# Narrower splits of the down units, first scale and shift in quarters, head copies ahead of the maxima

## The diff under test

Four things are edited. The splits of the down units cover only the columns that the unit fills (1536 or 1280 of 2048). The scale and the shift transfers are issued as four transfers each, with a semaphore for each quarter, and TensorE waits per quarter. Of the eight squares, two stay where they were and six come behind the first norm's scaled inputs; the first cast comes behind the copy of the scale rows, the second behind the shift columns. In the attention of D steps, the copy of the head output comes right after the weights instead of between the two maxima.

```diff
--- before.py
+++ after.py
@@ -214,7 +214,8 @@
     start_in = sem("start_in")
     x_in = sem("x_in")
     raw_in = [sem("raw_in0"), sem("raw_in1")]
-    head_in = [sem("scale_in"), sem("shift_in")]
+
+    head_in = [[sem(f"{name}_in{q}") for q in range(4)] for name in ("scale", "shift")]
     head_mm, head_turn = sem("head_mm"), sem("head_turn")
     mrow_ok = [sem("mrow_ok_act"), sem("mrow_ok_dve")]
     mod_in = [sem("mod_in0"), sem("mod_in1")]
@@ -281,6 +282,10 @@
         base = unit_base[f"ffn{f}"]
         return ((0, base, FIRST_PAIRS, 0), (1, base + 12, 4, 0), (2, base + 20, SECOND_PAIRS, FIRST_PAIRS),
                 (3, base + 30, 4, 0))
+
+    def down_width(part):
+
+        return HALF_TILES[part // 2] // 2 * PAIR
 
     def input_split(engine, r, k=DT - 1):
 
@@ -951,14 +956,10 @@
                 heads_out(n - 2)
                 heads_out(n - 1)
             weights_of(n)
-
-            late = SEQ[n][0] == "D"
-            if 2 <= n < NS - 1 and not late:
+            if 2 <= n < NS - 1:
                 heads_out(n - 2)
             if n + 1 < NS:
                 maximum(2 * n + 2)
-                if n >= 2 and late:
-                    heads_out(n - 2)
                 maximum(2 * n + 3)
         gate_of(5, 1.0, rb)
         heads_out(NS - 1)
@@ -2255,7 +2256,8 @@
         sp.dma_start(brows[:, 0, :], mb[0:P, :]).then_inc(start_in, 16)
         sp.dma_start(brows[0:MOD_ROWS - P, 1, :], mb[P:MOD_ROWS, :]).then_inc(start_in, 16)
         sp.dma_start(rot[:], a["rope_rotations"]).then_inc(start_in, 16)
-        sp.dma_start(mscale[:], mod_w[:, :, 0, D:2 * D]).then_inc(head_in[0], 16)
+        for q in range(4):
+            sp.dma_start(mscale[:, 2 * q:2 * q + 2], mod_w[:, 2 * q:2 * q + 2, 0, D:2 * D]).then_inc(head_in[0][q], 16)
 
         def ffn_src(f, part, i, s):
             if part in (0, 2):
@@ -2280,7 +2282,9 @@
                             dst = raw[:, slot, 0:kt * PAIR].rearrange("p (k c) -> p k c", c=PAIR)
                             load_unit(i * 2 + (base + s), slot, dst, ffn_src(f, part, i, s))
                             if isinstance(i, int) and base + i + s == 0:
-                                sp.dma_start(mshift[:], mod_w[:, :, 0, 0:D]).then_inc(head_in[1], 16)
+                                for q in range(4):
+                                    sp.dma_start(mshift[:, 2 * q:2 * q + 2],
+                                                 mod_w[:, 2 * q:2 * q + 2, 0, 0:D]).then_inc(head_in[1][q], 16)
                         for s in range(2):
                             if 2 * lo < mods:
                                 q = q0 + s
@@ -2338,12 +2342,12 @@
                                 pattern=[[-1, P]], channel_multiplier=1).then_inc(const_ok, 1)
         nc.gpsimd.memset(one, 1.0).then_inc(const_ok, 1)
 
-        def split_lo(n, slot):
+        def split_lo(n, slot, width=UNIT):
 
 
             pool.wait_ge(w_hi, n + 1)
-            for c in range(0, UNIT, UNIT // 4):
-                piece = slice(c, c + UNIT // 4)
+            for c in range(0, width, UNIT // 4):
+                piece = slice(c, min(c + UNIT // 4, width))
                 ins = nc.gpsimd.tensor_tensor(wl[:, slot, piece], raw[:, slot, piece], wh[:, slot, piece].bitcast(F32), ALU.subtract)
             ins.then_inc(w_lo, 1)
 
@@ -2364,10 +2368,13 @@
                             nc.gpsimd.tensor_tensor(tile_of(al, i * 2 + m), af[:, m, SH:WID],
                                                     tile_of(ah, i * 2 + m).bitcast(F32), ALU.subtract).then_inc(a_lo, 1)
                 else:
-                    n = count - 1 if part == 3 else count
+                    n = count - 1
                     with pool.Fori(0, n) as i:
-                        split_lo(i * 2 + (base + 2), base % 2)
-                        split_lo(i * 2 + (base + 3), (base + 1) % 2)
+                        split_lo(i * 2 + (base + 2), base % 2, down_width(part))
+                        split_lo(i * 2 + (base + 3), (base + 1) % 2, down_width(part))
+                    if part == 1:
+                        split_lo(n * 2 + (base + 2), base % 2)
+                        split_lo(n * 2 + (base + 3), (base + 1) % 2)
                     if part == 3 and not last:
                         split_lo(n * 2 + (base + 2), base % 2)
                         next_low(norm_of[f"ffn{f}"] + 1)
@@ -2388,11 +2395,11 @@
     def _(act):
         st = Steps(act, act_steps)
 
-        def split(n0, i=0):
+        def split(n0, i=0, width=UNIT):
 
             slot = n0 % 2
             act.wait_ge(raw_in[slot], (i * 16) + (n0 // 2 * 16 + 16))
-            nc.scalar.copy(wh[:, slot], raw[:, slot]).then_inc(w_hi, 1)
+            nc.scalar.copy(wh[:, slot, 0:width], raw[:, slot, 0:width]).then_inc(w_hi, 1)
 
         def root(r):
 
@@ -2466,17 +2473,17 @@
                     if part == 3:
                         z_shift_high(r + 1)
 
-                    def pair(i, more):
-                        if more:
+                    def pair(i, width):
+                        if width:
                             act.wait_ge(w_used, i + (used_base[f, part] + 1))
-                            split(base + 2, i)
+                            split(base + 2, i, width)
                         if part == 3:
                             if last:
                                 res_squares(r + 1, i, 0, res_base[f, part] + 1)
                             z_high(r + 1, i, 0, res_base[f, part] + 1)
-                        if more:
+                        if width:
                             act.wait_ge(down_mm[1], i + (res_base[f, part] + 1))
-                            split(base + 3, i)
+                            split(base + 3, i, width)
                         if part == 3:
                             if last:
                                 res_squares(r + 1, i, 1, res_base[f, part] + 1)
@@ -2485,12 +2492,13 @@
                                 for m in range(2):
                                     res_squares(r + 1, i, m, res_base[f, part] + 1)
                     cut = last and part == 3
-                    with act.Fori(0, count - 1 if cut else count) as i:
-                        pair(i, True)
+                    with act.Fori(0, count - 1) as i:
+                        pair(i, down_width(part))
                     if cut:
 
                         nc.scalar.activation(idle, one, ACT.Ln)
-                        pair(count - 1, False)
+
+                    pair(count - 1, 0 if cut else UNIT)
 
 
         act.dma_start(xin[:, 0:4, :], a["x_sample"].rearrange("b (t p) d -> p (b t) d", p=P)).then_inc(x_in, 16)
@@ -2508,17 +2516,22 @@
                            banks[g % 6].rearrange("p (k t) -> p k t", k=4)).then_inc(turn_act, 1)
         act.wait_ge(turn_act, 5)
         act.wait_ge(turn_dve, 3 + 5)
-        for k in range(DT):
+        def square(k):
             if k >= 2:
                 act.wait_ge(ssum_ok, k - 1)
             nc.scalar.activation(sg[:, k % 2, SH:WID], x[:, k], ACT.Square).then_inc(sq_ok, 1)
+
+        for k in range(2):
+            square(k)
+        head_rows(act, nc.scalar.copy, 0, 0)
         split(0)
-        head_rows(act, nc.scalar.copy, 0, 0)
         for k in range(DT):
             z_high(0, k // 2, k % 2, 0)
-        split(1)
         head_rows(act, nc.scalar.copy, 0, 1)
         z_shift_high(0)
+        split(1)
+        for k in range(2, DT):
+            square(k)
         for name in phases:
             if name.startswith("ffn"):
                 ffn(int(name[3]))
@@ -2732,11 +2745,15 @@
                 else:
                     st.mark(ins)
 
-        for k in range(DT):
+        def add_square(k):
             dve.wait_ge(sq_ok, k + 1)
             if k:
                 dve.wait_ge(ssum_ok, k)
             nc.vector.tensor_tensor(ssum, ssum, sg[:, k % 2, SH:WID], ALU.add).then_inc(ssum_ok, 1)
+
+
+        for k in range(2):
+            add_square(k)
         head_rows(dve, nc.vector.tensor_copy, 1, 0)
         head_mod(0)
         st.wait()
@@ -2899,8 +2918,9 @@
         pe.wait_ge(turn_dve, 3 + 5)
         pe.wait_ge(turn_act, 5)
         for b, w in enumerate((mscale, mshift)):
-            pe.wait_ge(head_in[b], 16)
             for k in range(DT):
+                if k % 2 == 0:
+                    pe.wait_ge(head_in[b][k // 2], 16)
                 for g in range(4):
                     ins = nc.tensor.matmul((psG, psU)[b][32 * g:32 * g + 2, 0, 0:2 * P], cs[:, k], w[:, k, g * 2 * P:(g + 1) * 2 * P],
                                            start=k == 0, stop=k == DT - 1)
```

## What the kernel has to compute

```python
def adaln(cond, w, b):
    m = jax.nn.silu(cond) @ w + b
    return m.reshape(cond.shape[0], 1, N_MOD, D_MODEL)       # D_MODEL = 1024, N_MOD = 9

def modulate(x, g, shift, scale):
    return rmsnorm(x, g) * (1.0 + scale) + shift

def swiglu(x, wg, wu, wd):
    return (jax.nn.silu(x @ wg) * (x @ wu)) @ wd              # hidden width 2816

def ffn_half(x, m, j, g, wg, wu, wd):
    return x + 0.5 * m[:, :, j + 2] * swiglu(modulate(x, g, m[:, :, j], m[:, :, j + 1]), wg, wu, wd)
...
for l in range(DEPTH):                                        # DEPTH = 2
    x = ffn_half(x, m, 0, ...)
    x = x + m[:, :, 5] * mixer(modulate(x, norm_g[l, 1], m[:, :, 3], m[:, :, 4]))
    x = ffn_half(x, m, 6, ...)
```

## Baseline

| what | value |
|---|---|
| median of 3 runs | 2706.86 us (2700.96 to 2708.43) |
| the profiled execution | 2705.54 us, span 2704.1 us |
| granted TensorE clock, mean of the span | 0.992 |
| TensorE (PE) busy | 2637.0 us, 98% |
| VectorE (DVE) busy | 1534.7 us, 57% |
| GpSimd (POOL) busy | 1200.9 us, 44% |
| ScalarE (ACT) busy | 930.5 us, 34% |
| subtractions to `wl`, POOL | 728 of 128x512, 1473 ns each |
| casts to `wh`, ACT | 182 of 128x2048, 1909 ns each |

### Profiler output for the unedited kernel

The page is one execution under the profiler, slowest core; times in us unless marked ns, Lnnn a source line. Parts: engine busy times, 40 slices in busy tenths (PEclk is TensorE's granted clock), DMA queues, the critical chain, the costliest instruction groups (busy, mean ns, idle before and its releaser), DMA issues.

```text
span 2704.1 us, 45233 instructions
## 1 busy us (share of the span) xinstructions
PE 2637.0 (98%) x17931; PEld 2552.0 (94%) x17931; DVE 1534.7 (57%) x2316; ACT 930.5 (34%) x1254; POOL 1200.9 (44%) x842
## 2 busy tenths in 40 slices
PE   6999999999988999999999999999999999999998
PEld 5999999999766999999999999999998999999998
DVE  5898588525676787528858874225463562221322
ACT  4222122442665533212243321223533453321223
POOL 2454455643100446545565564446432234454453
PEclk8999999999999999999999999999999999999999
DMA  7443342321100244233334433212312112222212
GB/s 277 141 142 126 121 155 86 103 89 49 57 1 1 94 144 151 71 132 125 106 126 140 140 105 113 78 60 72 97 51 71 52 48 78 74 62 88 72 55 77
DMA packets 208077, 258.92 MB, mean 96 GB/s; under 512 B 4964, under 2 KB 166376, under 8 KB 207976
## 3 DMA queue, kind: packets, MB, share of 16 engines
q1 hardware_dynamic: 207304, 254.88, 28.8%
q10 hardware_dynamic: 672, 2.62, 0.2%
HBM read 253.66 MB, written 3.82 MB: 95 GB/s over the span
## 4 chain that ended last, share of the span: by engine, by line
PE 85%; issue 5%; POOL 4%; DVE 4%; ACT 1%; DMA 1%; SPq 0%; DVEq 0%; POOLq 0%; ACTq 0%
PE psG L2778 13%; PE psG L2782 13%; PE psG L2780 13%; PE psU L2782 13%; PE psU L2778 13%; PE psU L2780 13%; POOL wl L2347 3%; PE psG L1166 1%; DMA mshift<-in_mod_w 1%; PE psB L1198 1%; DVE stat L920 1%; PE psU L996 1%; PE psU L1166 0%; PE psA L2773 0%; PE psB L2773 0%
## 5 line engine op out<-in xcount | busy, mean ns | idle before, releaser
L2347 POOL TENSOR_TENSOR wl<-raw,wh 128x512 fp32r<-128x512 f32 x728 | 1050.6, 1473 | 1286.3 <-ACT wh L2395 1227.0
L2395 ACT CAST wh<-raw 128x2048 fp32r<-128x2048 f32 x182 | 347.4, 1909 | 1044.4 <-PE psU L2782 836.5
L2557 DVE SCALAR_TENSOR_TENSOR macc<-mraw,cs,macc 128x512 f32<-128x512 f32 x448 | 426.4, 1019 | 5.6 <-DMA mraw<-in_mod_w 5.6
L2778 PE MATMUL psG<-hh,wh 128*128 128x386 f32 x1744 | 405.1, 313 | 2.1 <-DVE hl L2753 1.8
L2778 PE MATMUL psU<-hh,wh 128*128 128x386 f32 x1760 | 405.1, 311 | 1.5 <-issue 1.5
L2782 PE MATMUL psU<-hh,wl 128*128 128x386 f32 x1760 | 404.7, 311 | 0.0
L2780 PE MATMUL psU<-hl,wh 128*128 128x386 f32 x1760 | 404.0, 310 | 0.0
L2782 PE MATMUL psG<-hh,wl 128*128 128x386 f32 x1744 | 401.3, 311 | 0.0
L2780 PE MATMUL psG<-hl,wh 128*128 128x386 f32 x1744 | 400.6, 311 | 0.0
L2778 PEld LDWEIGHTS psU<-hh,wh 128*128 128x128 f32 x1760 | 271.5, 190 | 3.5 <-issue 2.9
L2778 PEld LDWEIGHTS psG<-hh,wh 128*128 128x128 f32 x1744 | 269.9, 190 | 5.2 <-issue 3.7
(11 more groups left out here) (590 smaller groups left out, 3684.0 us busy)
## 6 DMA issues: line engine op xcount, KB each, us to landing
mraw<-in_mod_w SPq DMA_DIRECT2D x64, 1024.0 KB, 5.1
raw<-in_ffn_w_gate SPq DMA_DIRECT2D x44, 1024.0 KB, 5.3
raw<-in_ffn_w_up SPq DMA_DIRECT2D x44, 1024.0 KB, 5.1
raw<-in_ffn_w_down SPq DMA_DIRECT2D x32, 768.0 KB, 4.4
raw<-in_ffn_w_down SPq DMA_DIRECT2D x32, 640.0 KB, 4.1
raw<-in_odd_w_in SPq DMA_DIRECT2D x12, 1024.0 KB, 5.1
raw<-in_even_w_in SPq DMA_DIRECT2D x9, 1024.0 KB, 5.2
mscale<-in_mod_w SPq DMA_DIRECT2D x1, 4096.0 KB, 15.0
```

Of the source, the lines that this page charges most:

```text
L2347: ins = nc.gpsimd.tensor_tensor(wl[:, slot, piece], raw[:, slot, piece], wh[:, slot, piece].bitcast(F32), ALU.subtract)
L2395: nc.scalar.copy(wh[:, slot], raw[:, slot]).then_inc(w_hi, 1)
L2557: ins = nc.vector.scalar_tensor_tensor(out=macc[:, c], in0=mraw[:, s, k], scalar=scalar, in1=macc[:, c], op0=ALU.mult, op1=ALU.add)
L2778: nc.tensor.matmul(ps, lhs_h, rhs_h[:, lo:hi], start=first, stop=False)
```

## On the chip

Change in run time: -0.48%.

The changed kernel takes 2692.45 us (median of 5 runs, 2691.76 to 2694.1), the kernel before 2707.85 us (5 runs, 2700.96 to 2708.43). The ratio is 0.9952, with a 95% interval from 0.9939 to 0.9964: some 13 us faster. Forecast were 2701.5 us, in a range from 2695 to 2707.

What follows compares the result with a forecast made beforehand. TensorE was taken to bound the kernel, busy for 98% of the span. About -4 us at the start, -1 us in the attention and nothing from the narrower splits gave -5 us, 2701.5 us, range 2695 to 2707.

Steps and rivals of the forecast that it cites:

- the narrower splits: Splits of ScalarE and GpSimd: unloading them wins nothing, since TensorE waits for a GpSimd split once, for 0.3 us.
- The start: Start of the kernel, quartered transfers and deferred squares: about -4 us in sum, the largest part of the forecast.
- the matmuls over the shift columns: At the start: three quarters of these 64 matmuls run during the transfer, leaving 16 behind its landing.
- the 4.8 us summed: At the start: 48 of 64 shift-column matmuls, 6.36 us in all, leave the path, so 4.8 us go.
- The scaled tiles: At the start, on VectorE: deferring six squares and the first cast lets the 16 tiles start some 5 us earlier.
- The colder TensorE: At the start: a colder TensorE may take back about 1 us of the gain.
- the sums of the deferred squares: Start: the deferred squares, due one tile after the first wide matmul, were expected about a microsecond ahead of that.
- The head copies: Attention: the copy moves ahead of the first maximum; of 8.3 us of TensorE waits, about -1 us is won.
- the copy delays the first maximum: Attention: the copy's 0.28 us delays the maximum, exponential and normalised weights, so most of TensorE's wait moves there.

## Looking back

### Why the time fell by 13 us and not by 5

**The main cause.** GpSimd's subtractions for the weights' low parts hold VectorE. In the first down part of FFN 0 and of FFN 2, VectorE has a modulation sum to take before the residual that frees TensorE's PSUM tile. With GpSimd still subtracting for 3.7 us of it, the sum took 7.6 us; with the subtraction cut from four pieces to three and begun 0.4 us sooner, 6.1 us. TensorE's gaps behind it fell from 1.94 and 1.07 us to 0.51 us and none in FFN 0, and from 1.91 and 1.03 us to 0.46 us and none in FFN 2. The narrower splits put into the kernel before, and nothing else, made it faster by a ratio of 0.9962 (0.9949 to 0.9975), against 0.9952 for the whole change, and made those two FFNs as short as the whole change does (3.06 and 4.59 us less, in all 7.65 us). With a further subtraction, of constants, behind each narrow split in the first down parts about half of what the gaps had lost came back (1.28 and 0.40 us), although the weights' low part was ready just as early: it is GpSimd's being at work that counts, not when its result is there. That only half came back fits GpSimd's time: having begun 0.4 us sooner than before the change, it was at work for 2.9 us of the sum and not for 3.7.

**The step that failed: the narrower splits were put at nothing, since TensorE "waits for a GpSimd split once, for 0.3 us".** They measured some 10 us alone, against 13 for everything. The wait itself was read rightly (0.3 us before, 0.4 us after), but the list of waits shows only whom TensorE waits for directly. Here GpSimd lengthens VectorE's instructions, and VectorE keeps TensorE waiting. Two things in the profile before pointed to it: gaps of TensorE of 1.94 and 1.07 us in FFN 0, which the profile puts down to "issue", and of 1.91 and 1.03 us in FFN 2, which it puts down to the residual; and one kind of VectorE instruction whose duration changes with what GpSimd does. The same 128x512 product-and-add, while GpSimd subtracts and after, in the kernel before:

```profile
239.11 1.77 DVE L2557 SCALAR_TENSOR_TENSOR macc<-mraw,cs,macc 128x512 f32<-128x512 f32 x1
...
240.81 1.40 DVE L2557 SCALAR_TENSOR_TENSOR macc<-mraw,cs,macc 128x512 f32<-128x512 f32 x2
```

That is 1.77 us against 0.70 us. GpSimd's last piece ended at 240.33 us (234.94 + 5.39), between the two.

The Trainium skill, "SBUF — State Buffer", section "Who interferes with whom", says that a VectorE instruction with two SBUF inputs contends with a GpSimd instruction that reads SBUF. The trace agrees on the lengthening, with 1.77 us against 0.70 us; GpSimd's subtraction pays too, with 6.77 us for four pieces beside the sums of squares at the start, against 5.39 us in the down part.

**The start (the transfers in quarters, six squares deferred) was forecast at -4 us and gave about -2.** That the matmuls over the shift columns would hide behind the transfer was right: 16 instead of 64 remained behind the landing, and the last of them ended 4.5 us earlier (40.65 to 36.17 us). Of the 4.8 us summed, 4.1 reached the first wide matmul. The scaled tiles moved up by 5 us as forecast, but VectorE was still at their lower parts: beside GpSimd's split of the first unit (25.49 to 31.40 us) these took 10.75 us instead of 8.63, until 37.11 us, and the copy of the shift rows that TensorE needs came behind them, at 37.13 us. Then two more things took back 2.3 us. The colder TensorE took 1.4 us instead of 1: in the profiled execution, after the shift columns in small groups with waits between, it ran its wide matmuls at half clock for 5.7 us instead of 2.9. And the sums of the deferred squares, expected a microsecond ahead of their use, came 0.9 us late: the six sums took 8.72 us, because they now run beside GpSimd's split of the second unit (41.13 to 47.90 us). It is the same holding as above, and it was not in the forecast. By this trace a faster TensorE would only have waited longer for them, as the last ended at 50.45 us and the norm sum began at 50.50. The quarters and the deferred squares put into the kernel before, and nothing else, measured a ratio of 0.9992 (0.9983 to 1.0001). How much of the start's gain is there in every execution stays open: of the five profiled kernels with the start unchanged, three reached the first norm sum at 52.2 to 52.4 us, and two, whose clock was at full speed again before the first wide matmul, at 50.3 to 50.4 us, as early as the two with the start changed (50.5 us), both of which ran their first wide matmuls at half clock. No profiled execution has the changed start and a full clock there; as the deferred sums are what the norm sum waits for, it is likely that the changed start then gains next to nothing.

**The head copies, moved ahead of the first maximum in the attention, were forecast at -1 us, and that holds within what can be told.** TensorE's wait for the head copy fell by 5.4 us and its wait for the normalised weights rose by 4.3 us; that the copy delays the first maximum and what follows it is the forecast's account, and these sizes fit it. The copy's move alone measured a ratio of 1.0004 (0.9995 to 1.0014). The stretch of the even mixer, which holds the attention, can be compared where the clock was at half for the same time: 20.5 us of it before and after, with 0.51 us gained (407.95 to 407.44), and 10.2 us of it with the start alone and with the copy's move alone, with 0.86 us between them (405.11 and 404.25).

**What remains is TensorE's clock.** The granted clock fell to half behind some of its gaps, in some executions and not in others. The two profiled executions, before and after, are 11.3 us apart: 1.8 at the start, 2.9 in FFN 0, 0.5 in the even mixer, 4.6 in FFN 2 and 1.5 in the odd mixer. In the one before, the clock fell at 1616.8 us, behind the gap of 1.91 us in FFN 2, for 3.4 us, which costs 1.7 us: that is why FFN 2 gained more than FFN 0. With the copy's move alone the same gap, 1.90 us, had no such fall, and FFN 2 was 1.55 us shorter than in the kernel before. In the odd phase the stretch was either 321.7 to 321.8 or 320.2 us, again by one fall of the clock, with no change to that phase.

The runs of the kernel before spread from 2696.94 to 2708.82 us and follow their mean clock: 2708.2 us at 0.990 (10 runs), 2702.6 us at 0.993 (10), 2699.3 us at 0.995 (8). Against a straight line through its 45 runs, at equal clock, the whole change is 9.6 us faster, the narrower splits alone 7.1, the start alone 1.3 and the head copies alone 0.5: they add up to 8.9. The other 3 us or so of the 13 go with the clock of the runs that were compared. Part of them is probably the change's own: the mean clock was 0.9944 over 29 runs of the three kernels that have narrower splits and the old start and heads (both narrowed, GpSimd's alone, and with the further subtraction), against 0.9924 over those 45 runs of before and 0.9925 over 22 runs with the start or the head copies alone; a step of 0.002 is 3.6 us on that line. In the profiles the fall in FFN 2 stands in two of the three kernels with full splits and in none of the four with narrower ones. Where the other falls went, and whether shorter gaps are what makes them rarer, is not shown. The whole change itself, with a start that is longer at half clock, had 0.993 over 5 runs.

The forecast of 2701.5 us was 0.4 us less than its own -5 us from 2706.86 us gives, which changes nothing above.

### What to carry to other kernels

Work taken off an engine that nobody waits for can still pay, if that engine makes another one slower that somebody does wait for: look at whether the durations of one instruction differ with what its neighbours do, not only at the list of waits. A gap of the busiest engine that the profile puts down to "issue" is worth following to the engine whose result stands ahead of it in program order. And when work is moved to hide it, ask what it will run beside in its new place: here sums that took 0.83 us each took up to 1.73 us once they ran beside GpSimd.

### What the runs showed of the hardware

Sums of two SBUF tiles of 128x640 on VectorE took 0.83 us each with GpSimd idle and 1.72 us beside its subtraction. From the timelines at the start, before first, then after:

```profile
21.55 0.83 DVE L2739 TENSOR_TENSOR rstd<-rstd,sg 128x640 f32<-128x640 f32 x1
```

```profile
43.20 1.72 DVE L2752 TENSOR_TENSOR rstd<-rstd,sg 128x640 f32<-128x640 f32 x1
```

Even tiny ones are held: the scale of the first norm, 128x16, took 1.14 us beside GpSimd before (29.19 us) and 0.18 us after (23.98 us), when GpSimd had not begun. An instruction of the modulation sum that reads one tile and a column of scalars (`macc<-mraw,cs`, 128x512) is held too: 1.51 us beside GpSimd's subtraction (237.68 us, before) and 0.48 us without it (50.37 us, after). And a GpSimd subtraction whose two inputs are one broadcast constant, 1.22 us for 128x512, holds VectorE as well: the product-and-add beside it took 1.53 us (236.68 us, with the further subtraction), against 1.77 us beside a subtraction of weights.
